# Attention: a group's gate product in two pieces of 256 columns on GpSimd, and mask parts and zeroing in other units

**Profile.** The page is one execution under the profiler, slowest core; times in us unless marked ns, Lnnn a source line. Parts: engine busy times, 40 slices in busy tenths (PEclk is TensorE's granted clock), DMA queues, the critical chain, the costliest instruction groups (busy, mean ns, idle before and its releaser), DMA issues.

```text
span 2534.5 us, 32678 instructions
## 1 busy us (share of the span) xinstructions
PE 2475.3 (98%) x11664; PEld 2018.1 (80%) x11664; DVE 1648.7 (65%) x2526; ACT 985.9 (39%) x1622; POOL 340.8 (13%) x315
## 2 busy tenths in 40 slices
PE   8999999999999999999999999999999999999998
PEld 4578888788887888887888888888888897886677
DVE  5898876777776343458766666666562226998873
ACT  2357655100003222336666400001432116887851
POOL 1240000000002000123000000000010002557731
PEclk9899999999999999999999999999999999999999
DMA  8716657855553710333554754431335472345621
GB/s 299 271 56 232 219 207 264 320 197 185 189 174 113 187 46 1 133 116 125 183 174 158 302 188 150 150 133 50 117 116 145 141 189 71 92 112 156 169 67 67
DMA packets 219077, 396.89 MB, mean 157 GB/s; under 512 B 59441, under 2 KB 136369, under 8 KB 218929
## 3 DMA queue, kind: packets, MB, share of 16 engines
q1 hardware_dynamic: 203696, 336.21, 39.8%
q10 hardware_dynamic: 15232, 58.72, 6.3%
HBM read 285.83 MB, written 115.08 MB: 158 GB/s over the span
## 4 chain that ended last, share of the span: by engine, by line
PE 82%; DVE 8%; issue 4%; POOL 3%; ACT 1%; DMA 1%; SPq 0%; DVEq 0%; POOLq 0%; ACTq 0%
PE banks L2341 22%; PE banks L2343 22%; PE banks L2342 22%; PE banks L2432 2%; PE banks L2856 2%; PE banks L2874 2%; PE banks L2641 1%; PE banks L2373 1%; PE banks L2642 1%; PE banks L2643 1%; DVE neg_max L2278 1%; POOL probs L1171 1%; DVE Hlo L1880 1%; DVE X L1872 1%; DVE T L1919 1%
## 5 line engine op out<-in xcount | busy, mean ns | idle before, releaser
L2035 DVE SCALAR_TENSOR_TENSOR X<-banks,mod,X 128x512 f32<-128x512 f32 x512 | 380.9, 750 | 225.5 <-PE banks L2343 225.4
L2341 PE MATMUL banks<-Hhi,Whi 128*128 128x512 f32 x1248 | 494.1, 396 | 5.3 <-DVE U L1970 3.1
L2342 PE MATMUL banks<-Hlo,Whi 128*128 128x512 f32 x1248 | 488.0, 391 | 0.0
L2343 PE MATMUL banks<-Hhi,Wlo 128*128 128x512 f32 x1248 | 487.8, 391 | 0.0
L2341 PE MATMUL banks<-MB,Whi 128*128 128x512 f32 x1024 | 401.6, 392 | 2.2 <-DVE X L2035 2.2
L2343 PE MATMUL banks<-MB,Wlo 128*128 128x512 f32 x1024 | 399.5, 390 | 0.0
L2342 PE MATMUL banks<-MB,Whi 128*128 128x512 f32 x1024 | 399.4, 390 | 0.0
L1255 ACT ACTIVATE Whi<-stage 128x2048 fp32r<-128x2048 f32 x59 | 112.9, 1913 | 616.8 <-PE banks L2343 576.2
L2341 PEld LDWEIGHTS banks<-Hhi,Whi 128*128 128x128 f32 x1248 | 235.5, 189 | 58.3 <-issue 7.2
L2342 PEld LDWEIGHTS banks<-Hlo,Whi 128*128 128x128 f32 x1248 | 235.5, 189 | 50.4 <-issue 2.4
L2343 PEld LDWEIGHTS banks<-Hhi,Wlo 128*128 128x128 f32 x1248 | 235.4, 189 | 49.3
(11 more groups left out here) (247 smaller groups left out, 3868.4 us busy)
## 6 DMA issues: line engine op xcount, KB each, us to landing
stage<-w SPq DMA_DIRECT2D x64, 1024.0 KB, 6.1
hidden<-slot SPq DMA_DIRECT2D x112, 512.0 KB, 2.7
MB<-hidden ACTq DMA_DIRECT2D x56, 1024.0 KB, 5.6
stage<-ada_w SPq DMA_DIRECT2D x48, 1024.0 KB, 6.4
x_saved<-X SPq DMA_DIRECT2D x32, 512.0 KB, 2.9
stage<-w_in SPq DMA_DIRECT2D x13, 1024.0 KB, 6.2
X<-x_saved SPq DMA_DIRECT2D x24, 512.0 KB, 7.0
MB<-hidden SPq DMA_DIRECT2D x8, 1024.0 KB, 10.7
```

What stands on the lines that cost most here:

```text
L2035: nc.vector.scalar_tensor_tensor(out=X[:, k, half(hf)], in0=Dn[:, i % D_BANKS, :], scalar=gate[:, k:k + 1], in1=X[:, k, half(hf)], op0=ALU ...
L2341: nc.tensor.matmul(out_bank, whi, xhi, start=start, stop=False, skip_group_check=onto)
L2342: nc.tensor.matmul(out_bank, whi, xlo, start=False, stop=False, skip_group_check=onto)
L2343: return nc.tensor.matmul(out_bank, wlo, xhi, start=False, stop=stop, skip_group_check=onto)
```

**Starting point.**

- median of 3 runs: 2536.93 us (2535.57 to 2539.57)
- profiled execution: 2536.62 us, its span 2534.5 us
- busy share of the span: TensorE 98%, VectorE 65%, ScalarE 39%, GpSimd 13%
- granted TensorE clock: 0.991
- kind B: about 2290 to 2425 us of the span
- busy in 2361 to 2392 us, inside kind B: TensorE 29.08, VectorE 27.77, ScalarE 25.43, GpSimd 22.33 of 31 us
- idle time of TensorE before the transposes: 14.8 us, of it 9.5 us put down to GpSimd's scaling

**Reference program.**

```python
x = first_block(...)                      # two earlier blocks, untouched by the change

# second_block: h = rmsnorm(x); proj = h @ w_in; split into q_a, k_a, v_a, g_a, q_b, k_b, v_b, g_b
o_a = _gqa_blocked(q_a, k_a, v_a) * jax.nn.silu(g_a)          # kind A: 8 heads over all 1024 keys
o_b = _neighbourhood_attn(q_b, k_b, v_b, na_rpb[l])           # kind B: 8 heads, 8 x 16 window of a 16 x 64 grid
o_b = o_b * jax.nn.silu(g_b)
mixed = jnp.concatenate([o_a, o_b], axis=-1)
x = x + mixed @ w_out[l]

# inside _neighbourhood_attn
sc = jnp.einsum('bjqhd,bkjchd->bhjqkc', qb, k_band).astype(jnp.float32) * scale
sc = jnp.where(mask, sc + bias.astype(jnp.float32), -jnp.inf)
p = jax.nn.softmax(sc, axis=(-2, -1)).astype(v.dtype)
o = jnp.einsum('bhjqkc,bkjchd->bjqhd', p, v_band)
```

**Change tried.** The gate's product for a group is made in two instructions of 256 columns in two successive units (lags 9 and 10) in place of one of 512 at lag 9; a semaphore `half_gated` counts the first pieces, `mixed_done` the second ones (it replaces an unused semaphore's declaration, `ta_ready`). The three mask parts of the second head go from units 5, 6, 7 to 3, 6, 7 (6, 7, 7 in the first pair of kind B), those of the next pair's first head from 13, 14, 15 to 11, 14, 15. Zeroing of padding goes from units 0 and 1 to 2 and 3, that of the windows from 5 and 9 to 6 and 10. The last three groups are gated whole, as before.

```diff
@@ -1193,33 +1193,41 @@
                     for k0, k1, q0, q1 in outside:
                         nc.gpsimd.memset(x[:, g, k0:k1, q0:q1].bitcast(F32), 0.0).then_inc(window_zeroed, 1)
 
-            def gated(T, g, tile):
+            def gated(T, g, tile, piece=None):
 
                 e = g // 2 % 2
                 part, hf = slice(e * HD, (e + 1) * HD), g % 2
-                reach(pool, mixed_done, T("vg", g))
-                pool.wait_ge(os_done, T("vg", g + 1))
-                dst = X[part, bass.ds(tile, 1), half(hf)].rearrange("p a n -> p (a n)")
-                nc.gpsimd.tensor_tensor(dst, OS[part, g % 2, :], dst, ALU.mult).then_inc(mixed_done, 1)
+                if piece == 1:
+                    pool.wait_ge(half_gated, T("vg", g + 1))
+                else:
+                    reach(pool, mixed_done, T("vg", g))
+                    pool.wait_ge(os_done, T("vg", g + 1))
+                a, b = (0, H) if piece is None else (piece * H // 2, (piece + 1) * H // 2)
+                dst = X[part, bass.ds(tile, 1), hf * H + a:hf * H + b].rearrange("p a n -> p (a n)")
+                nc.gpsimd.tensor_tensor(dst, OS[part, g % 2, a:b], dst, ALU.mult)                     .then_inc(half_gated if piece == 0 else mixed_done, 1)
 
             def attend(T, kind, i, before, last):
                 for u in range(PAIR):
                     if u % 4 == 1:
-                        reach(pool, mixed_done, T("vg", (u - 9) // 4))
+                        reach(pool, half_gated, T("vg", (u - 9) // 4))
+                    if u % 4 == 2:
+                        reach(pool, mixed_done, T("vg", (u - 10) // 4))
                     for w, k in lagged(u, 2, kind, before):
                         scale(T, w, k)
-                    if kind == "B" and before == "A" and u < 2:
-                        zero_pad(T, u)
-                    if kind == "B" and before == "A" and u in (5, 9):
+                    if kind == "B" and before == "A" and u in (2, 3):
+                        zero_pad(T, u - 2)
+                    if kind == "B" and before == "A" and u in (6, 10):
                         zero_window(T, u // 4 - 1)
-                    if kind == "B" and u in (5, 6, 7):
-                        mask_bias(T, 1, u - 5)
-                    if (kind == "B") != last and u in (13, 14, 15):
-                        mask_bias(T, 0, u - 13, ahead=1)
-                    for w, k in lagged(u, 9, kind, before):
-                        if w % 4 == 3:
-                            pool.wait_ge(probs_scaled, T("v", u - 1))
-                            gated(T, w // 4, tile_of(kind, i, w < 0))
+                    for part, at in enumerate((6, 7, 7) if before == "A" else (3, 6, 7)):
+                        if kind == "B" and u == at:
+                            mask_bias(T, 1, part)
+                    if (kind == "B") != last and u in (11, 14, 15):
+                        mask_bias(T, 0, max(u - 13, 0), ahead=1)
+                    for piece in range(2):
+                        for w, k in lagged(u, 9 + piece, kind, before):
+                            if w % 4 == 3:
+                                pool.wait_ge(probs_scaled, T("v", u - 1))
+                                gated(T, w // 4, tile_of(kind, i, w < 0), piece)
 
             def tile_of(kind, i, previous):
                 return i + (4 if kind == "B" else 0) - (1 if previous else 0)
```

More of the change, by code:

```diff
@@ L439, in build @@
     tb_ready = sem("tb_ready")
-    ta_ready = sem("ta_ready")
+    half_gated = sem("half_gated")
     hi_done, lo_done = sem("hi_done"), sem("lo_done")
```

**Predicted.** Kind B was taken as bound by GpSimd's in-order work, with TensorE's transposes waiting for its scalings. 18 us of stalls, less 3 us caught up, less 4 us won: 11 us more, 2548 us, range 2539 to 2556.

**After the run.** The edit cost 0.88% of the run time.

The changed kernel takes 2559.05 us (median of 4 runs, 2556.03 to 2561.61) where the kernel before takes 2536.25 us: the ratio is 1.0088, 95% interval 1.0073 to 1.0103, 22.8 us slower by the medians. It was forecast slower, at 2548 us, with a range up to 2556. Measured once more beside the kernel before, the changed kernel took 2558.88 us for 2538.94, 19.9 us more, so the loss is 20 to 23 us. The profiled execution has a span of 2554.8 us, 20.3 us above that of before.

The account below looks back on a forecast made before the run.

Parts of the forecast that it names:

- six waits of about 3.7 us: Kind B, units 3 and 11: GpSimd would stand 3.7 us for the head's bias load, six times.
- each scaling to be 3 us late: Kind B, GpSimd: the scaling behind the held-up mask part starts about 3 us late, after 1.98 us of idleness before.
- less 3 us that the engines catch up behind the stalls: Kind B, behind the six stalls: the engines win back 3 us of the 18 us lost.
- the scaling just in time for the transposes: Kind B: the scaling is already just in time for TensorE's transposes, so most of its 3 us delay is lost.
- credited with 4 us: Kind B gate on GpSimd: splitting it wins 0.3 us in each of 13 groups, 4 us; kind A wins nothing.
- estimate of 0.77: GpSimd: a gate piece of 256 columns takes about 0.77 us, against 1.28 us for 512 columns.
- 0.3 us for each group: Kind B: scaling, piece and two waits take some 2.0 us, against 2.57 us with a whole gate; 0.3 us credited.
- 18 us of waits: Kind B, three pairs at unit 3 and three at 11: six times 3 us lost to the bias load.
- The other side that was named: Bias loads land near 5 us after issue, leaving SyncE's queue earlier; the split's 4 us remain, 2533 us; faster 0.10.

**Why the prediction had the sign and the cause right and the size wrong.**

- **The main cause is the wait for the load of the bias.** The change moves the first mask part of a head two units earlier (a unit is one tile of 128 queries of one head), to where the head's bias has not yet landed, and GpSimd works in order, so the scaling behind the mask part is held up as well, and TensorE's transposes with it. Forecast: six waits of about 3.7 us. Measured: six, of 1.43 to 5.28 us, 22.9 us in all. With the bias loaded ahead of queries and keys, and GpSimd's program unchanged, the waits fall to 1.9 us and the kernel from 2559 to 2534.17 us (ratio to the kernel before 0.9986, interval 0.9977 to 0.9995). With the first mask part moved to units 6 and 14, and the loads in their old order, it takes 2534.75 us. With nothing but the mask parts moved, and every gate whole, it takes 2561.87 us, the whole loss.
- **What a wait costs was sized nearly right for a clock that stays up.** The forecast took each scaling to be 3 us late, since 1.98 us of a wait of 3.7 us and a mask part of 1.2 us lay in GpSimd's idle time. Five of the six waits, all but the short first one, lie in a stretch of 40 units of kind B (from unit 3 of its second pair to unit 11 of its fourth). With ten extra matmuls in each of these waits, so that TensorE stayed at work, the stretch takes 97.63 us, against 81.76 us with the bias loaded first: 15.9 us, 3.2 us for each wait.
- **The step that failed: "less 3 us that the engines catch up behind the stalls".** Behind the stalls time was lost and not won. The transposes wait for the scaling, so TensorE is idle for 2.8 us and more in each long wait, and behind it the granted clock is 0.50, the lower of its two levels (1.2 for 2.4 GHz), for three to four us. From the scaling behind a wait to the fourth one after it the changed kernel took 9.1 to 9.4 us, and with TensorE kept at work 7.8 to 8.1 us; the same stretch without a wait, with the bias loaded first, took 8.2 to 8.4 us, between the two. So with the clock up the engines do catch up, about 0.4 us each time, some 2 us against 3 in the forecast, and these are already taken off in the 15.9 us. The clock takes 1.2 us each time in these four units, and 5.4 us over the whole stretch (103.03 us against 97.63), a term that the forecast did not have. The profile of before has the clock at 1.00 all through kind B and could not show it; but the forecast itself had the scaling just in time for the transposes and then 3 us late, which leaves TensorE without work, and should have raised the question. The Trainium skill (TensorE: Matmul & The Clock Gate, section "What's actually happening") says that the array's clock is gated down to half when it has been idle and let up again by activity; this trace agrees, by the 0.50 behind 2.83 us of idle time and by its staying at 1.00 where the gaps were 0.59 and 1.00 us.
- **The pieces were credited with 4 us and bring some 2 to 3.** Both without the long waits, the kernel with pieces takes 2534.17 us and the one with whole gates 2536.52 us, 2.4 us apart. In the stretch of 40 units, where by the forecast 3 us of the gain lay (ten of the 13 groups of kind B that are gated in pieces), it is 0.7 us, 81.76 against 82.44 us. The length of a piece was right (0.73 us for an estimate of 0.77). But 0.3 us for each group took the unit of the gate by itself. GpSimd's timeline in the kernel before, around a gate with no mask part behind it:

```profile
2374.37 0.69 POOL L1171 TENSOR_SCALAR probs<-probs,rden 128x512 f32<-128x512 f32 x1 [0.24 <-DVE rden L2284]
2375.34 1.28 POOL L1203 TENSOR_TENSOR X<-OS,X 64x512 f32 x1 [0.27 <-POOL probs L1171]
2376.90 0.69 POOL L1171 TENSOR_SCALAR probs<-probs,rden 128x512 f32<-128x512 f32 x1 [0.28 <-POOL X L1203]
2377.94 0.69 POOL L1171 TENSOR_SCALAR probs<-probs,rden 128x512 f32<-128x512 f32 x1 [0.35 <-DVE rden L2284]
```

The scaling behind the gate comes 2.5 us after its predecessor, and the next one only 1.04 us after that: the delay was made up one unit later.
- **The sum.** Forecast: 18 us of waits, 3 us off for catching up, 4 us off for the pieces, 11 us slower. Measured over the 40 units: 1.2 us off for all of the change but its long waits (81.76 us with the bias loaded first and one wait of 1.9 us left, 82.94 before), 15.9 us for the waits with the clock up, 5.4 us for the clock, 20.1 us slower (103.03 us). The whole kernel was 19.9 us slower in the measurement that the 103.03 us belong to, and 22.8 us in the first one. The other side that was named, loads that land near 5 us after their issue because the parts leave SyncE's queue earlier, did not come: they landed after 8.0 us (7.8 before). It took a new order of the loads to get 4.9 us.

**What to carry to other kernels.**

Before work that needs a loaded tile is moved earlier on an engine, subtract the load's issue from the time at which the work would now ask for it, and compare that with issue to landing: here 4.1 us against 7.8. Where it falls short, the wait holds up everything behind it on that engine, and the cheaper remedy may be the order of the loads, which here was a change of one word's place. Where a forecast wait leaves TensorE without work for as long as here (2.8 us and more), reckon with a term for the clock behind it, here over 1 us each time and more than the engines caught up, and look at the granted clock in the profile after.

**What the runs showed of the hardware that was not expected.**

- With TensorE idle for 2.83 us the granted clock fell to 0.50; with 1.56 us (the one wait that was left with the bias loaded first) it stayed at 1.00. The fall did not wait for the work to come back. In the gap of 4.42 us of the changed kernel, which ended at 2356.99 us, the clock was down while TensorE still stood (columns: stretch, length, busy time and count of TensorE, its weight loads, VectorE, ScalarE and GpSimd, then the granted clock, DMA share and GB/s):

```profile
2356.25:2356.50 0.25, 0.00 (x0) 0.00 (x0) 0.00 (x0) 0.00 (x0) 0.25 (x1) 1.00 0.00 0
2356.50:2356.75 0.25, 0.00 (x0) 0.00 (x0) 0.00 (x0) 0.00 (x0) 0.25 (x1) 0.59 0.00 0
```

  In the gap of 2.83 us, which ended at 2376.61, it was at 1.00 to the end and fell 0.4 us after work had resumed, so a reader who looks at the gap alone can miss it.
- The landing of a load hung on what was issued before it: the same bias load took 8.0 us from issue to landing behind a head's six loads of queries and keys, and 4.9 us ahead of them.
- A product of two float32 operands on GpSimd takes 0.73 us for 256 columns and 1.28 us for 512, 2.15 ns a column, so by estimate about 0.18 us is fixed. The Trainium skill (GPSIMD Engine Reference, section "Elementwise — side-by-side cycle accounting") has about 2.6 cycles an element at 1.2 GHz; 2.15 ns are 2.58 cycles, so the trace agrees.
